# Hybrid decoder trunk on eight cores: states loaded behind the first weights, RG weights two FFN units later, and a new written-out order

## The chip, the cores and the metric

One Trainium2 chip, all eight cores. Each core computes the whole two-layer trunk for one of the eight prompts and for 16 of the 128 running sequences, with all the weights; the cores exchange nothing. The metric is the device time of the slowest core, in microseconds. A core has TensorE (PE, matmuls), VectorE (DVE), ScalarE (ACT, table functions), GpSimd (POOL, which here only issues the weight DMAs) and SyncE (SP, which issues all other DMAs).

## What is computed

The reference, cut to what matters:

```python
def run_trunk(x, rg_conv_in, rg_h_in, sc_in):
    for i in range(2):
        hn = _rmsnorm(x, norm_mix_pre[i])
        if i == 0: m = _rglru_block(hn, ...)      # z = hn @ w_in (gate, xr); width-4 causal conv of xr;
                                                  # r, ig = sigmoid(block-diagonal matmuls); a = exp(-8 r softplus(-lam));
                                                  # h_t = a_t h_{t-1} + sqrt(1 - a_t^2) ig_t xc_t; m = (h * gelu(gate)) @ w_out
        else:      m = _shortconv_block(hn, ...)  # bg, cg, v = hn @ w_in; m = (bg * conv3(cg * v)) @ w_out
        x = x + _rmsnorm(m, norm_mix_post[i])
        f = (silu(h2 @ wg) * (h2 @ wu)) @ wd      # h2 = _rmsnorm(x, norm_ffn_pre[i]); d_ff = 2816
        x = x + _rmsnorm(f, norm_ffn_post[i])
```

The model width is 1024. A prompt has 16 + 2048 tokens and starts from zero states; a running sequence has four new tokens and starts from three stored states (conv, h, short conv).

## The kernel before

A core's 2128 tokens (2064 of the prompt, then 64 of the running sequences) are cut into six tiles of 354 or 355 tokens: three groups g of two tiles n. Channels lie on the partitions in eight chunks. A group goes through the stages RG (layer 0 mixer), out projection, FFN 0 (22 units of a gate and an up half, then a down projection of eight output chunks by 22 matmuls), short conv, out projection, FFN 1. While a group is in FFN 1 and its down projection, the RG stage of the next group runs between its units, so that PE has work while ACT and DVE do the long RG chain.

Weights do not fit in SBUF. They are 96 pieces per group of 512 KB in bf16, converted by the DMA from 1 MB of fp32, and pass through 14 slots (`WR`). `fetches()` (L108) gives the order of the 300 fetches, in which `RG_AT` (L41) says ahead of which FFN 1 unit the next group's RG weights stand; `FILLS` (L101) gives each fetch its slot. POOL goes through this list in order (L1122): for each fetch it waits until the readers of the slot's last content are done (`spent`, L445) and issues. In the first group the out projection and the first eight FFN units are fetched once for each tile.

The order of PE, ACT and DVE is written out step by step: `PE_ORDER`, `ACT_ORDER`, `DVE_ORDER` (L55, L76, L88) are strings in which each character takes the next step of one stream ("0" and "1" the main stages of the two tiles, "p" and "q" the first norm of the next group's tiles, "a" to "d" the RG projections, convs and activations by tile and parity of the block, "e" to "h" the gates, gelus and recurrences, "z" constants); in `PE_ORDER` a second character is the PSUM bank. `weave` (L218) walks the string. A planner outside the kernel made the strings; the tuples that the streams yield are its sort keys and do nothing at run time. All waits on semaphores follow from the data, so any order that respects them gives the same result, and a step that is not ready holds up everything behind it on its engine.

ACT's functions live in table sets, and a change of set is an instruction of its own (ACT_TABLE_LOAD), placed by the compiler according to the order of the activations.

At the start SP loads x of tile 0 in four parts, then `PST` (460 KB: 96 columns of states for each chunk, which the last tile alone reads, and 19 columns of norm weights, conv weights and biases, which are needed at once), then x of tile 1 once the first weight has landed (`moves`, L1144). POOL starts with the first weight when the second part of x is there.

Of the kernel before, what the change touches and what calls it, by code (L numbers as in the profile page):

```python
# [5 lines left out]
F32 = mybir.dt.float32  # L6
# [15 lines left out]
R_CONV, R_H, R_SC, R_NORM, R_RGCW, R_RGCB, R_GAB, R_GXB, R_LAM, R_SCW = 0, 48, 64, 96, 104, 108, 109, 110, 111, 112  # L22
NPST = 115
# [17 lines left out]
RG_AT = {2: (0, 1, 8), 6: (2, 3), 10: (4, 5, 9), 14: (6, 7)}  # L41
# [14 lines left out]
    "p0a2a3a0a1b2b3e4e5e6e7b0b1a2a3f4f5f6f7a2a3e4e5e6e7b0b1q2b0b1f4f5f6f7c2c3c0c1d2d3g4g5g6g7d0d1c2c3h4h5h6h70405060200010704"  # L56
    "c205d0g6g7g4g5d1c3d206d3h7h4h5h60001020307040506000112131714151612130700011405060203070001050416020307000106151412131715"
    "101114161213171510111416121317151011040602030705000114161213171510111416121317151011140602030705000104160203071500010406"
    "021307151011140612131715001104060203070500010402060305170004070102030605041017121113100517060401020305070016041112131517"
    "101614121103171510141316020701050207040105p0031217141611101512a017a1a2a30406050700021304e6e5e701e6131517161012q314151117"  # L60
    "1603001214131511101706c2c3140516c0c112g5g7g4g613b0b1150704060012f7f4f6f501b2d0d1b3171416d0h5a2h7h5a3h4d1070506141217e413"
    "10e4e7e51112130600141715a0a10602030400010607020513141011c20607c3c0c105b2g406g7g5g400b31102b0b1f7f5f4f6d2d30705d2d30406h7"
    "h5h40001h702131516100403070506011204101317051611141200130705160100071412130615011004070203060501000407020316050100060407"
    "021315111013161415171211101316141517121110131604050702010003060405070201000306041517121110131614151712010003060415171211"
    "000316141517120110031614151712110016131405170200010603040507020100060413050207030106001402050417111316121710151304010607"
    "020003041501161712101314151107161213171004010506040103051217p604101113151216a0a117a2a3040506e7e400e501e70203140506171011"
    "14q213171015111614c217c310050102050106c2c3g4g5g7g6b0b1b2b3140517d0d1161213141517f6101211f613f4f5171016121411151317h610h4"
    "02h6h511d2d3a0a114a2a317c0c1e61514e7020306050704020003060105070402101316c0g5g7g4g612e5c1e7030406b2b30507f40001f6f5f402b0"
    "b1d2d307d0d106h504h7h5h6020001030417050216070011031415121700161311040512070006031415111710120603140501070002060304050107"
    "001206030405010207100613141511121017161314151112101716131415110200070613141511020007060304050102000706130405011210171613"  # L70
    "041501121017161304051112101716031415011210171603141511021007031604050102000706030405021100060107030504020600111317151201"
    "040603050001071204161315101117121406131015161112171410030501130605020104060507101211141615131700120104060503070002010416"
    "050307000206111415131711100214060503070100120416151317111012041615131711101214160503070100020416151317111012040605030711"
    "101214160503171110121406150317111012141615171311"
)
ACT_ORDER = (  # L76
    "ppppppzeaqaaaaaabaaabbabfbeaaaqabbbqqbbbaaafbbbbbaabbbbcgcccccdcccdddhd000000c0000000000c00dddddc0g0ccc00dhddddcccccdddd"
    "d00001111110111111111100110101011000101111111111100001111111110000000000100000000000011011011110011111111011001001001100"
    "0000100110110000000000000000001101101100110110p0p10pp0111111111111111111e0110a11aaaa0qq10aa1q1q10a1a1a1101c1gccccccccc10"
    "b01bbbb0bbbbbfd1ddd1dddddha1a01daaaaaa10a1ae010000110gc00c0ccc0c0cc01bc00bbbbbbcbb0d000bfh000dd00dd0dddd1111d00010001000"  # L80
    "000000010101101101100111101111111101011111011101011001100001001111111111000000001111110000000000110000110010011011011111"
    "0011111110110010010011000010000110111100000000000000000011001100110110p10p0111pp1011111111111111ea0aaa1a10a110qaq1a01qq1"
    "aa11010c01gcccccfc01ccc1bdb11b1bbbbbbb111d1d1dd1ddhddd1aea1a00c00000011cccccaag0aaaaa0b0ccccb00000bb0bbbb00bbf00hd0d000d"
    "d00ddddd11000000000000000011d1001111011101100111101101101111111111110101010100110000101111111111001100000000000011100001"
    "110000110010011011011101011111101101101001001100000000101100001000000000000001110000111111001101000111111111111111111010"
    "100110001011100001111011111000111000000000011100001100100111111111111111111"
)
DVE_ORDER = (  # L88
    "zpppppppppzaaaaaaaabbbbbbbbeaaaaaaaaeeeeefbbbbbbbbeqqqqqqqqfffffcfccccccceedfdddddddfeeeccfffcccchgccqg0gg00ggd0000ddddd"
    "ddhhh00000000hghhggggghh0h0hh0001110011101001110111110010111111111110000111111110000100010000000010000000001110100001001"  # L90
    "100111000011010001100001111000010000111001011100010011110011111110000010011101011011p0ppp1110ppppppppp0111aaaaa11110aaa0"
    "111111110eqqqq1011qqq1q0q1qqqq1ee1e1eecccccccc011gbbbbbbbgbg01g01ggfddddddddfffff1aaaaaaa0ah1101hhehhh101eeeee01000011cc"
    "cc0ccccbbbbgbbbb0dddddfdgddgggg00fffff1h0000hhhhh00010000110000000011110100110011110001111011101001011111111110000000001"
    "111101100111100000000100000110000101010001100001110000111000111101100000000100001100011111111100010000111111110000000011"
    "11011110p1110ppp0ppppppppp111aaaaaaaa101110e0111111110qqqq101qqq1qqqqqee1ccccccc01ccc01e0eeqbbbbgbbbb1ddddd1ddddd1gg1g1g"
    "g1fff1f1ff1110h1aaaaaaaahh1chhhccc1c0ccccc00000011g0eb0bbbbbbbeeeeeggggg0fddfdddddddd00ffff0000h000hh0h0100hh11000000001"
    "111000111001101100011101101110001111111111001100000011101110011110000000010000000001100001101110000111000011000011000011"
    "000011001001000111111111111011001010001111111101111111100001010011111111111110111101111101101111011110111010001110111110"
    "01011100001111111100001111011001111000011111111111"
)  # L100
FILLS = (  # L101
    "0123456789abcd013542abcd789601abc3542d789601abc3542d789601abc3542d786901abc3542d786901abc357869abc432690ad1b32690ad57c48"
    "1b32690ad57c481b32690ad57c481b32690ad57c481b23609ad57c481b23609ad571b23c496ad523c8074ad523c18096b74ad523c10896b74ad523c1"
    "0896b74ad523c10869b74ad253c10869b74ad253c10869b74ad253c10869"
# [200 lines left out]
def build(TP):  # L305
# [13 lines left out]
    with ExitStack() as es:  # L319
# [86 lines left out]
        def pcol(c, r):  # L406
            return PST[:, c, r:r + 1]

# [872 lines left out]
```

## Time and profile before

| | us |
|---|---|
| median of three runs | 1534.47 (1532.18 to 1636.43) |
| the profiled execution | 1533.22 |
| its span, slowest core (core 1) | 1531.7 |
| span of its fastest core (core 4) | 1516.1 |
| PE busy | 1460.4 (95%) |
| DVE busy | 776.3 (51%) |
| ACT busy | 774.0 (51%) |
| DMA on the weight queue | 63.5% of 16 engines |

A busy PE is not PE at its peak: ends of matmuls are modelled, and a matmul at the lower clock level counts as busy for twice as long. Shares of busy time are averages over stages with different limits, so the rows below go by stretches.

### The profile page before, as it was taken

To read this page: it belongs to the slowest core of one execution; us is meant where nothing else is said; L and a number is where in the kernel's file an instruction comes from. 1 tells how busy PE (TensorE), PEld (TensorE's weight loads), DVE (VectorE), ACT (ScalarE), POOL (GpSimd) and SP (SyncE) were. 2 spreads that over 40 slices of the span, in tenths; PEclk is the share of its full clock that TensorE was granted. 3 is DMA by queue.
4 is the path that set the end of the run, shared out by engine and by line. 5 is a ranking of instruction groups with operands and counts; after the bars stand their busy time and mean duration, and the time that the engine had idled before them with its cause. 6 is when DMAs were issued, how large, how long until landed. Compare 5 with 4: busy or idle time off the path is not lost.

```text
span 1531.7 us, 24036 instructions; the slowest of 8 cores (1516.1 to 1531.7 us)
## 1 busy us (share of the span) xinstructions
PE 1460.4 (95%) x9410; PEld 920.4 (60%) x9410; DVE 776.3 (51%) x1362; ACT 774.0 (51%) x1283; POOL 158.7 (10%) x304
## 2 busy tenths in 40 slices
PE   4789999999999999999999999999999999999996
PEld 2445666665666656666666656665666666666664
DVE  4895321666676446421366776645642137763113
ACT  4897212445879475622334677667461233453122
POOL 2011110101110001010101101100101010100100
PEclk9999999999999999999999999999999999999998
DMA  9789793939796639784674966565859376573822
GB/s 191 125 136 168 119 159 48 151 42 162 130 152 102 97 85 198 132 144 77 111 124 85 175 119 110 94 116 134 147 121 163 63 123 107 95 126 59 151 53 88
DMA packets 48210, 183.01 MB, mean 119 GB/s; under 512 B 5344, under 2 KB 5344, under 8 KB 47584
## 3 DMA queue, kind: packets, MB, share of 16 engines
q0 software_dynamic: 43200, 157.31, 63.5%
q1 hardware_dynamic: 4896, 24.16, 4.7%
q8 instruction: 75, 1.23, 0.3%
q14 instruction: 39, 0.32, 0.1%
HBM read 329.58 MB, written 9.14 MB: 221 GB/s over the span
## 4 chain that ended last, share of the span: by engine, by line
PE 81%; DMA 10%; ACT 4%; DVE 2%; issue 1%; POOL 0%; POOLq 0%; SPq 0%; DVEq 0%
PE PS L140 81%; DMA WR<-wts 10%; ACT AR L140 3%; ACT L140 1%; DVE HNT L140 1%; DVE AR L140 1%; DVE Y L140 0%; ACT RSTD L140 0%; ACT SQ L140 0%; DVE X L140 0%; DMA X<-xin 0%; POOL WR L150 0%; ACT SIL L140 0%; DVE OST L140 0%; DVE G L140 0%
## 5 line engine op out<-in xcount | busy, mean ns | idle before, releaser
L140 PE MATMUL PS<-HNT,WR 128*128 128x355 bf16 (+4 forms) x6144 | 972.2, 318 | 36.2 <-DMA WR<-wts 18.9
L140 PEld LDWEIGHTS PS<-HNT,WR 128*128 128x128 bf16 x6144 | 603.5, 99 | 388.7 <-issue 28.5
L140 PE MATMUL PS<-AR,WR 128*128 128x355 bf16 (+1 forms) x2304 | 361.7, 313 | 4.0 <-ACT AR L140 2.4
L140 DVE TENSOR_TENSOR AR<-SIL,PS 128x355 bf16<-128x355 f32 (+1 forms) x264 | 137.2, 523 | 389.6 <-PE PS L140 350.1
L140 PEld LDWEIGHTS PS<-AR,WR 128*128 128x128 bf16 x2304 | 222.4, 97 | 132.4 <-DMA WR<-wts 3.3
L150 POOL DMA_DIRECT2D WR<-wts x300 | 158.5, 530 | 1323.0 <-PE PS L140 1288.2
L140 ACT ACTIVATE SIL<-PS 128x355 f32<-128x355 f32 (+1 forms) x264 | 121.8, 467 | 312.5 <-PE PS L140 285.1
L140 ACT ACTIVATE SQ<-PS 128x355 bf16<-128x355 f32 (+1 forms) x192 | 90.5, 471 | 233.3 <-PE PS L140 224.7
L140 ACT ACT_TABLE_LOAD x126 | 161.7, 1283 | 13.3 <-PE PS L140 9.0
L140 PE MATMUL PS<-G,WR 128*128 128x355 bf16 (+1 forms) x768 | 124.2, 319 | 9.3 <-DMA WR<-wts 7.0
L140 DVE TENSOR_TENSOR SQ<-SQ 128x710 bf16<-128x710 bf16 (+3 forms) x112 | 53.0, 473 | 142.8 <-ACT SQ L140 141.0
L140 PEld LDWEIGHTS PS<-G,WR 128*128 128x128 bf16 x768 | 75.6, 99 | 54.3 <-issue 8.0
L140 ACT ACTIVATE Y<-PS,PST 128x355 f32<-128x355 f32 (+1 forms) x192 | 107.0, 558 | 0.0
L140 DVE TENSOR_TENSOR Y<-Y,RSTD 128x1420 f32<-128x1420 f32 (+2 forms) x50 | 78.6, 1572 | 42.0 <-ACT RSTD L140 41.9
L140 DVE SCALAR_TENSOR_TENSOR HNT<-X,PST,RSTD 128x355 bf16<-128x355 f32 (+1 forms) x160 | 83.3, 583 | 32.4 <-ACT RSTD L140 32.3
L140 DVE SCALAR_TENSOR_TENSOR AR<-PS,PST,AR 128x355 f32<-128x355 f32 (+2 forms) x144 | 82.8, 575 | 4.4
L140 ACT ACTIVATE AR<-AR 128x710 f32<-128x710 f32 (+3 forms) x96 | 75.8, 793 | 14.4 <-DVE AR L140 12.8
L140 ACT ACTIVATE SQ<-X 128x1420 bf16<-128x1420 f32 (+2 forms) x42 | 55.9, 1330 | 43.4 <-DVE X L140 37.5
L140 DVE TENSOR_TENSOR X<-X,Y 128x1420 f32<-128x1420 f32 (+2 forms) x42 | 65.7, 1564 | 1.2
L140 DVE SCALAR_TENSOR_TENSOR AR<-AR,PST 128x355 f32<-128x355 f32 (+3 forms) x112 | 59.6, 533 | 9.9 <-ACT AR L140 7.8
L140 ACT ACTIVATE AR<-PS 128x357 f32<-128x357 f32 (+3 forms) x72 | 40.1, 558 | 35.3 <-PE PS L140 35.1
L140 ACT ACTIVATE AR<-AR,PST 128x355 f32<-128x355 f32 (+2 forms) x48 | 27.8, 579 | 57.1 <-DVE AR L140 57.1
(46 smaller groups left out, 449.4 us busy)
## 6 DMA issues: line engine op xcount, KB each, us to landing
WR<-wts POOLq DMA_DIRECT2D x300, 512.0 KB, 9.3
yout<-X SPq DMA_DIRECT2D x10, 710.0 KB, 10.9
Y<-xin SPq DMA_DIRECT2D x8, 710.0 KB, 9.0
HNT<-xin SPq DMA_DIRECT2D x4, 1420.0 KB, 11.4
X<-xin SPq DMA_DIRECT2D x4, 355.0 KB, 5.6
X<-xin SPq DMA_DIRECT2D x2, 710.0 KB, 13.4
yout<-X SPq DMA_DIRECT2D x4, 355.0 KB, 2.4
PST<-pst SPq DMA_DIRECT2D x1, 460.0 KB, 8.7
```

The costliest lines, as they stand in the source:

```text
L140: ins = make(*args, **kw)
L150: return self.e.dma_start(**kw)
```

## The change

States and rows become two tensors. `ROWS` (19 columns, 76 KB) takes the place of `PST` at the start; `STATES` (96 columns, 384 KB) is loaded by SP after x of tile 1 and after the 25th weight has landed, with a semaphore of its own that DVE waits for in the last tile. `RG_AT` moves each batch of RG weights two FFN 1 units back. The four strings are new. In the planner's keys of the first down projection tile 1's chunks follow tile 0's at a distance of six, so its first chunk stands between tile 0's last two; and its model of landings has changed, which is to be seen in the strings alone. No computing instruction is added or removed, and PE has 9410 matmuls before and after.

```diff
-R_CONV, R_H, R_SC, R_NORM, ... R_SCW = 0, 48, 64, 96, ... 112
-NPST = 115
+R_CONV, R_H, R_SC, NSTATE = 0, 48, 64, 96
+R_NORM, R_RGCW, R_RGCB, R_GAB, R_GXB, R_LAM, R_SCW, NROW = 0, 8, 12, 13, 14, 15, 16, 19
-RG_AT = {2: (0, 1, 8), 6: (2, 3), 10: (4, 5, 9), 14: (6, 7)}
+RG_AT = {4: (0, 1, 8), 8: (2, 3), 12: (4, 5, 9), 16: (6, 7)}
 PE_ORDER = (
-    "p0a2a3a0a1b2b3e4e5e6e7b0b1a2a3f4f5f6f7a2a3e4e5e6e7b0b1q2b0b1f4f5f6f7c2c3c0c1d2d3g4g5g6g7d0d1c2c3h4h5h6h70405060200010704"
+    "p0a2a3a0a1b2e4b3e5e6e7b0a2a3q4f5f6b1f7f4a2a3e5b0e6e7e4b1b2b3c0c1f5f6f7f4c0c1g5g6d2g7g4d3d0d1c2c3h5h6h7h4050001g6g7g4g502"
...
 ACT_ORDER = (
-    "ppppppzeaqaaaaaabaaabbabfbeaaaqabbbqqbbbaaafbbbbbaabbbbcgcccccdcccdddhd000000c0000000000c00dddddc0g0ccc00dhddddcccccdddd"
+    "ppppzppeaaqaaabaqaaaaqqabfbbbeaaaabbbbbbaaaaacbfbbgbccccbbbbdbcccccdhddd00c0000cc00c000000c0000ddddd0ccc0cc00dghdddddddd"
...
 FILLS = (
-    "0123456789abcd013542abcd789601abc3542d789601abc3542d789601abc3542d786901abc3542d786901abc357869abc432690ad1b32690ad57c48"
+    "0123456789abcd013542abcd879601abc3542d879601abc3542d879601abc3542d876901abc3542d876901abc35426901dc835401dc5401dcab72683"
...
                     ins.then_inc(proj_mm[n], 1)
-                    yield at + (n, 0, m)
+                    yield (g, 2, m + 6 * n, n) if st == 1 else at + (n, 0, m)
...
-                            step.up(dve.tensor_copy(XRS[:, :, 0:3], PST[:, c, R_CONV:R_CONV + 48].rearrange("p (s t) -> p s t", t=3)))
+                            dve.wait_ge(states_in, 16)
+                            step.up(dve.tensor_copy(XRS[:, :, 0:3], STATES[:, c, R_CONV:R_CONV + 48].rearrange("p (s t) -> p s t", t=3)))
...
-                sp.dma_start(out=PST[:, :, :], in_=pst[:, :, :]).then_inc(pst_in, 16)
+                sp.dma_start(out=ROWS[:, :, :], in_=rows[:, :, :]).then_inc(rows_in, 16)
                 yield (0,)
                 sp.wait_ge(*landed(order[0]))
                 for h in range(2):
                     sp.dma_start(out=X[:, 1, 4 * h:4 * h + 4, :], in_=xin[1, :, 4 * h:4 * h + 4, :]).then_inc(x_in[1][h], 16)
                     yield (0,)
+                sp.wait_ge(*landed(order[24]))
+                sp.dma_start(out=STATES[:, :, :], in_=states[:, :, :]).then_inc(states_in, 16)
+                yield (0,)
```

## Rows read from the trace of the kernel before

**Rows 1.** Cores: span and mean granted clock of TensorE.
```profile
core 1: 1531.7 us, clock 0.986
...
core 4: 1516.1 us, clock 0.991
```

**Rows 2.** Windows: stretch, length, busy and count by engine, granted clock, DMA share, GB/s.
```profile
160.00:1519.65 1359.65, 1339.62 (x8716) 850.91 (x8714) 660.42 (x1176) 655.99 (x1104) 137.25 (x260) 0.99 0.66 115
170.00:330.00 160.00, 160.00 (x1052) 102.50 (x1050) 62.86 (x109) 48.03 (x95) 17.95 (x34) 1.00 0.73 110
```

**Rows 3.** Waits of PE, 160 to 1519 us: total, times, longest.
```profile
PE PS L140 <- DMA WR<-wts: 16.6, 11, 3.5
PE PS L140 <- DVE HNT L140: 1.4, 8, 0.2
PE PS L140 <- ACT AR L140: 0.9, 1, 0.9
PE PS L140 <- ACT SQ L140: 0.5, 2, 0.3
```

**Rows 4.** Timeline of PE: start, us, matmuls, and the idle time before them.
```profile
368.31 7.92 PE L140 MATMUL PS<-HNT,WR 128*128 128x355 bf16 x40 [2.73 <-DMA WR<-wts]
...
918.80 9.01 PE L140 MATMUL PS<-HNT,WR 128*128 128x355 bf16 x48 [2.40 <-DMA WR<-wts]
...
1398.82 8.67 PE L140 MATMUL PS<-HNT,WR 128*128 128x354 bf16 x56 [0.66 <-DMA WR<-wts]
```

**Rows 5.** Windows around two of the stalls and around 888 us.
```profile
366.00:372.40 6.40, 4.09 (x17) 2.22 (x18) 1.52 (x4) 2.31 (x4) 0.00 (x0) 0.74 1.05 179
...
888.00:898.00 10.00, 8.85 (x41) 4.31 (x40) 6.25 (x13) 9.88 (x11) 0.00 (x0) 0.83 0.30 118
...
1068.80:1075.60 6.80, 3.30 (x12) 1.64 (x12) 0.87 (x2) 1.42 (x4) 0.53 (x1) 0.75 0.87 188
```

**Rows 6.** Timeline of PE at the start.
```profile
27.54 4.27 PE L140 MATMUL PS<-HNT,WR 128*128 128x358 bf16 x16 [3.23 <-DMA WR<-wts]
...
35.17 5.05 PE L140 MATMUL PS<-HNT,WR 128*128 128x355 bf16 x32 [2.15 <-DMA WR<-wts]
...
45.42 3.92 PE L140 MATMUL PS<-HNT,WR 128*128 128x355 bf16 x16 [3.98 <-DMA WR<-wts]
```

**Rows 7.** Windows of the start.
```profile
17.00:49.40 32.40, 22.28 (x114) 12.54 (x115) 20.13 (x36) 14.88 (x22) 2.13 (x4) 0.89 1.03 191
49.40:124.20 74.80, 61.34 (x355) 35.04 (x353) 65.77 (x102) 72.41 (x108) 9.39 (x18) 0.93 0.81 129
124.20:160.00 35.80, 34.11 (x221) 21.40 (x222) 18.68 (x29) 22.46 (x38) 4.34 (x9) 1.00 0.97 156
```

**Rows 8.** Chain that ended last: start, us, what; two weight landings.
```profile
351.45 16.72 DMA WR<-wts
...
1392.63 6.06 DMA WR<-wts
```

**Rows 9.** Page, DMA queues and issues: count, KB each, us to landing.
```profile
q1 hardware_dynamic: 4896, 24.16, 4.7%
...
WR<-wts POOLq DMA_DIRECT2D x300, 512.0 KB, 9.3
...
PST<-pst SPq DMA_DIRECT2D x1, 460.0 KB, 8.7
```

**Rows 10.** Table loads: group of the page, then rows of ACT's timeline.
```profile
L140 ACT ACT_TABLE_LOAD x126 | 161.7, 1283 | 13.3 <-PE PS L140 9.0
...
114.18 1.28 ACT L140 ACT_TABLE_LOAD   x1
115.47 1.26 ACT L140 ACTIVATE AR<-AR,HC 128x355 f32<-128x355 f32 x2
...
124.15 0.47 ACT L140 ACTIVATE SIL<-PS 128x355 f32<-128x355 f32 x1
```

More of the change, by code:

```diff
@@ L60 @@
[L60 to L67, printed above, removed]
@@ new lines @@
+    "161710140112131516171014111213151617000401021315161710141112131516170004010203050607000401120305060700040112131516171014"
+    "111203150617101411021315061700040201030506070002040115030600050702010403000615121711151304000211160705141013120116171514"
+    "10131211161714050012031117161415101213011706040500010203070604p5000102130706040500a2a311171614a0a1q51217e6e413e6e4000106"
+    "14121017111316141512c0c117c216c314g5g7g610g41115171610141112131517060004010203060500070401120306151017141112131615100704"
@@ new lines @@
+    "010203060500b207b3b0b10416d2d3f5d0f7f4f6d105h7a2a3a0h4h6h5a102e7e4e6e50307c2c304c0b2b3g6g5g7g4c106b0b1d2f5f7d304f6f5d0d1"
+    "12h7h6h5h413021700010605040307121001160514131711120015161413171001020506040307000112050604030700010502061403070001050206"
+    "030710141115121610131714110502060013171411151216101317141115121610130704111512060003071411151216101317141115121600030704"
+    "010512060003070401050216001317141105121600130704050102060003070504011602000607030501040206001715131117121405060100130705"
@@ L313, in build @@
     wts = nc.dram_tensor("wts", [W_ALL, 128, SLOT], F32, kind="ExternalInput").ap()
-    pst = nc.dram_tensor("pst", [128, KC, NPST], F32, kind="ExternalInput").ap()
+    rows = nc.dram_tensor("rows", [128, KC, NROW], F32, kind="ExternalInput").ap()
+    states = nc.dram_tensor("states", [128, KC, NSTATE], F32, kind="ExternalInput").ap()
     yout = nc.dram_tensor("yout", [NGRP * NTILE, 128, KC, W], F32, kind="ExternalOutput").ap()
@@ L329, in build @@
         SIL = sb("SIL", [128, NTILE, W])
-        PST = sb("PST", [128, KC, NPST])
+        ROWS = sb("ROWS", [128, KC, NROW])
+        STATES = sb("STATES", [128, KC, NSTATE])
         OST = sb("OST", [128, KC, NOUTST])
@@ L406, in pcol @@
         def pcol(c, r):
-            return PST[:, c, r:r + 1]
+            return ROWS[:, c, r:r + 1]
         banks = Banks()
@@ L708, in shortconv @@
                     yield (g, 3, n, c)
-                    act.wait_ge(pst_in, 16)
+                    act.wait_ge(rows_in, 16)
                     act.wait_ge(cv_done[n], v)
@@ L804, in constants @@
             def constants():
-                LAMV, T0 = PST[:, :, R_LAM], TMPV[:, 0, :]
-                act.wait_ge(pst_in, 16)
+                LAMV, T0 = ROWS[:, :, R_LAM], TMPV[:, 0, :]
+                act.wait_ge(rows_in, 16)
                 act.activation(out=T0, in_=LAMV, func=AF.Abs).then_inc(lam_done, 1)
@@ L934, in shortconv @@
                         dve.wait_ge(out_state, out_count.value)
-                        step.up(dve.tensor_copy(CS[:, :, 0:2], PST[:, c, R_SC:R_SC + 32].rearrange("p (s t) -> p s t", t=2)))
+                        dve.wait_ge(states_in, 16)
+                        step.up(dve.tensor_copy(CS[:, :, 0:2], STATES[:, c, R_SC:R_SC + 32].rearrange("p (s t) -> p s t", t=2)))
                         step.up(dve.tensor_copy(CS[:, :, 2:6], CV[:, 2 + tp:2 + tp + NSC].rearrange("p (s t) -> p s t", t=ST)))
@@ L1072, in rg @@
                         dve.wait_ge(state_step, state_count.value)
-                        state_count.up(dve.tensor_tensor(TMP16[:, :, :], a0, PST[:, cs, R_H:R_H + NS], op=ALU.mult))
+                        dve.wait_ge(states_in, 16)
+                        state_count.up(dve.tensor_tensor(TMP16[:, :, :], a0, STATES[:, cs, R_H:R_H + NS], op=ALU.mult))
                         dve.wait_ge(state_step, state_count.value)
@@ L1100, in constants @@
             def constants():
-                LAMV, T0, T1 = PST[:, :, R_LAM], TMPV[:, 0, :], TMPV[:, 1, :]
-                dve.wait_ge(pst_in, 16)
-                dve.tensor_scalar(HGB[:, 0, :], PST[:, :, R_GAB], 0.5, None, op0=ALU.mult).then_inc(hgb_done, 1)
-                dve.tensor_scalar(HGB[:, 1, :], PST[:, :, R_GXB], 0.5, None, op0=ALU.mult).then_inc(hgb_done, 1)
+                LAMV, T0, T1 = ROWS[:, :, R_LAM], TMPV[:, 0, :], TMPV[:, 1, :]
+                dve.wait_ge(rows_in, 16)
+                dve.tensor_scalar(HGB[:, 0, :], ROWS[:, :, R_GAB], 0.5, None, op0=ALU.mult).then_inc(hgb_done, 1)
+                dve.tensor_scalar(HGB[:, 1, :], ROWS[:, :, R_GXB], 0.5, None, op0=ALU.mult).then_inc(hgb_done, 1)
                 dve.tensor_scalar(T1, LAMV, -1.0, 0.0, op0=ALU.mult, op1=ALU.max).then_inc(const_set, 1)
@@ L1260 @@
             f(state_sconv[0, s0:s1]).reshape(NS * 2, D),
+        ], axis=0)
+        rows = np.concatenate([
             f(norm_mix_pre), f(norm_mix_post), f(norm_ffn_pre), f(norm_ffn_post),
@@ L1264 @@
         ], axis=0)
-        assert pst.shape == (NPST, D), pst.shape
+        assert rows.shape == (NROW, D) and states.shape == (NSTATE, D)
         in_maps.append({"xin": tile_layout(x, TILES, W), "wts": wts,
-                        "pst": np.ascontiguousarray(pst.reshape(NPST, KC, 128).transpose(2, 1, 0))})
+                        "rows": np.ascontiguousarray(rows.reshape(NROW, KC, 128).transpose(2, 1, 0)),
+                        "states": np.ascontiguousarray(states.reshape(NSTATE, KC, 128).transpose(2, 1, 0))})
     res = run_bass_kernel_spmd(nc, in_maps, core_ids=list(range(N_CORES)))
```

78 lines of the change are left out of this document (39 added, 39 removed).

## The prediction, made before the changed kernel was run

> **What bounds the kernel now.** I read the cores first. The profiled execution took 1533.2 us, 1.3 us under the median of the runs shown (1534.47), and its slowest core spans 1531.7 us; the same program spans 1516.1 us on core 4 [rows 1]. So up to 16 us hang on something that is not the amount of work. The busy table puts TensorE (PE) at 95%, which could be read as "nothing to gain". I therefore took a stretch in which PE waits for nothing: 1052 matmuls in 160.00 us, 152.1 ns each, at a granted clock of 1.00 [rows 2]. From 160 us to the last matmul (1519.65 us) there are 8716 matmuls in 1359.65 us [rows 2]. At 152.1 ns they need 1325.7 us. So 34.0 us are lost after 160 us, and the reader should see where:
>
> - Waits for weights: 16.6 us, 11 waits, the longest 3.5 us [rows 3].
> - [...] A quarter of 6.4 to 6.8 us is 1.7 us, four times: 6.7 us.
> - The rest, 34.0 - 16.6 - 6.7 = 10.7 us: 2.8 us of short waits on VectorE (DVE) and ScalarE (ACT) [rows 3], 1.7 us from the 0.83 clock of 888 to 898 us [rows 5], and some 6 us of slightly long steps that no row names.
>
> Before 160 us it is different. PE waits three times for weights (3.23, 2.15, 3.98 us) up to 45.42 us [rows 6]. Then ACT is the bound: from 49.4 to 124.2 us it is busy 72.41 of 74.80 us, with DVE close behind at 65.77 [rows 7]. The DMA engines are at 1.03 and 0.97 of their time before and after that stretch, and at 0.81 within it.
>
> **Why weights come late.** A weight is fetched when its slot's last reader is done, and POOL takes its list in order. For each fetch I counted, in the written-out order, the matmuls from the point at which POOL can issue it to its first use: its lead. In the old order 20 of the 286 fetches that wait for a slot have a lead under 50 matmuls (7.6 us at 152.1 ns), five under 40. The fetch issued at 1392.63 us has 40, 6.1 us; its landing took 6.06 us and PE stalled 0.66 us [rows 4, 8]. The stall at 368.31 is of another kind: a lead of 96 (14.6 us), but a landing of 16.72 us, because three RG weights of the next group, issued just before it, and the next group's x were in front of it, with the DMA engines full (1.05) [rows 5, 8].
>
> **The change, part by part.**
>
> *States out of the front.* Of the 460 KB of PST [rows 9], 96 of 115 columns (384 KB) go; 76 KB stay. SP's queue moved 24.16 MB in 4.7% of the span, 72 us, or 2.98 us per MB [rows 9], so 384 KB cost 1.2 us of all engines. Bounds: 0 (the weights were not behind it) and 8.7 us (its whole landing). I take 1.2, since the engines are full there [rows 7]: the three weight waits end 1.2 us earlier. Besides, the third of these weights (the gate half of block 2) is now first used after 112 matmuls instead of 104, eight matmuls (1.2 us) done under the wait. Together 2.4 us.
>
> *States put back* behind the 25th weight. SP's next transfer is x of the next group, which waits for the end of the short conv stage, so nothing queues behind that wait; the new wait on DVE stands in the last tile alone, so nothing waits there either. What it takes is 1.2 us of DMA time. If the gap before 124 us (0.81 [rows 7]) takes it, nothing; if it falls among the FFN weights (0.97), whose leads are 75 to 91 in the new order, the full 1.2. I take 0.6.
>
> *Planned order of ACT.* Grouping its functions as Exp+Ln, Exp+Tanh, Gelu+Tanh, Silu+Tanh (Square, Copy, Identity everywhere) and counting a load wherever the set must change, the old order gives 126 table loads, the number in the row [rows 10]; the new one gives 94. In the ACT-bound stretch 12 become 8, at 1.283 us each: 5.1 us. With the 2.4 us that is 7.5. Upper bound: DVE leaves 74.80 - 65.77 = 9.0 us; lower bound 0, where one of the three others holds the stretch. With ACT down to 67.3 us and DVE at 65.8, both are nearly full, so I take 6.0.
> [...]
>
> *RG weights two units later, new slots, new PE order.* The count of matmuls is the same, 9410. The leads are not: none under 57 (8.7 us), one under 60, 8 under 70, 18 under 80, where the old order had 5, 23, 26 and 30 under 40, 60, 70, 80. The five long stalls: the weight of 368.31 goes from 96 to 238 matmuls, that of 564.07 from 53 to 119, of 918.80 from 56 to 129, of 1072.40 from 38 to 95, of 1398.82 from 40 to 104. Against the median landing of 9.3 us [rows 9] the short ones of 57 to 77 (8.7 to 11.7 us) are just enough, against 16.72 us not. So of 16.6 us I take 15.0 (bounds 8 and 16.6), and with the four long stalls their 6.7 us of low clock (bounds 3.4 and 6.7).
> The late RG weights cost nothing: their leads are 292 matmuls (44 us) and more.
> [...] The row says that early issue of one weight made another late: 16.72 us behind the RG weights. [...]
>
> *Tile 1 in tile 0's down projection.* In the new order tile 1's first chunk stands between tile 0's last two in the first group. The old first down projection lies in the stretch without a wait [rows 2], and those of the other groups wait for weights alone, so the interleaving itself is worth 0: what covers the norm of tile 0 there is tile 1's projection, before as after. If that cover were gone, Ln, Exp and eight normalised chunks (some 5 us) would show three times.
>
> *Rest.* Of the 10.7 us I take 2.0: in the 50 activations from 882 us on, where ACT is busy 9.88 of 10 us after 888 [rows 5], 16 loads become 10. The 12 us after the last matmul stay.
>
> **Sum.** 6.0 - 0.6 + 15.0 + 6.7 + 2.0 = 29.1 us; 1533.2 - 29.1 = 1504.1 us.
>
> **Rivals.**
> 1. *The start gives nothing*, the change doing there not what it says. ACT has less to do, but DVE (65.77 us of work) or the weights hold the stretch. For it: DMA at 0.97 from 124 us on; against it: 0.81 before. Without 5.4 us: 1509.5.
> 2. *One or two of the short leads are missed.* 18 weights with under 80 matmuls; one that lands in 16.7 us instead of 9.7 costs 7.0 + 1.7 = 8.7 us. Against: most stand where only FFN weights move. 1513 to 1521.
> 3. *The same for four or more*, because all leads were evened out and any crowded queue now hits several: four are 34.8 us, 1539, slower than before; over 2% slower from seven on. The fourth decides.
> 4. *Nothing is left of the stalls.* All 16.6 us, the 9.0 us that DVE allows, and 8 of the 10.7: 1.6 + 3.0 + 6.0 = 10.6 more, 1493.5.
> [...]
>
> **How the numbers follow.** Forecast 0.52 (own range 1498 to 1510), rival 1: 0.15, 2: 0.15, 3: 0.05, 4: 0.13. The range of 1494 to 1521 us takes in the forecast, the first two rivals and half of the fourth, 0.88; without either end it would fall under 0.8. Two per cent, about what a measurement of this kernel can tell from no change, is 1503.8 us: just the forecast. Below it lie half of the forecast and rival 4, 0.39, and a little of rival 1 where the later stalls go altogether, 0.42 in all; above 1565 us lies 0.03, the worse half of rival 3; the rest, 0.55, is within 2%.
>
> **What would show it.** Right: waits of PE for weights after 160 us under 4 us; granted clock of 1.00 from 160 us to the end; 94 table loads; the cores closer together than 15.6 us; the first Silu of the FFN at about 118.7 us instead of 124.15 [rows 10]. Wrong at the start: ACT waiting for DVE or PE before that Silu. Wrong later: waits for weights in new places behind a landing over 9.7 us, or PE waiting for normalised chunks or RG output at a group's turn, where the chain from tile 0's last gate to the out projection has 99 matmuls (15 us) instead of 137 in the first turn.

## The result, and the profile after

The changed kernel takes 1516.28 us (median of four runs, 1514.91 to 1517.59); the kernel before, run beside it, 1536.65 us. Medians, here and below, are of all runs, while ratios leave out the slow ones, such as the 1636.43 us among the four of the kernel before, whose other three have a median of 1534.47. The ratio is 0.9865, 95% interval 0.9817 to 0.9914: a gain that is clear of 1 and under 2%. The forecast was 1504 us, the range 1494 to 1521. The profiled execution took 1514.9 us, 18.3 us less than that of before; 29.1 were forecast.

Cores of the changed kernel (span, mean granted clock), against [rows 1]:

```profile
core 0: 1505.6 us, clock 0.991
core 1: 1511.7 us, clock 0.990
...
core 6: 1513.3 us, clock 0.989
```

They lie within 7.7 us (15.6 before), and the slowest is now core 6. I read core 1 on, so that like stands against like. Windows of core 1 (columns as in [rows 2]), against [rows 2, 5, 7]:

```profile
160.00:1499.60 1339.60, 1332.15 (x8724) 849.94 (x8721) 659.71 (x1176) 620.40 (x1076) 137.27 (x260) 1.00 0.67 116
170.00:330.00 160.00, 160.00 (x1052) 102.49 (x1051) 61.33 (x106) 47.22 (x94) 17.96 (x34) 1.00 0.68 108
17.00:49.40 32.40, 23.06 (x120) 12.69 (x119) 18.60 (x33) 16.15 (x23) 2.12 (x4) 0.89 1.03 188
49.40:121.60 72.20, 57.26 (x343) 33.50 (x341) 65.61 (x100) 66.46 (x104) 8.99 (x17) 0.93 0.83 135
121.60:160.00 38.40, 34.19 (x221) 21.25 (x220) 20.63 (x31) 22.21 (x38) 4.75 (x9) 1.00 1.01 164
...
372.40:382.00 9.60, 7.79 (x35) 3.88 (x36) 9.24 (x13) 7.00 (x11) 0.00 (x0) 0.82 1.01 229
888.00:898.00 10.00, 10.00 (x67) 6.42 (x66) 8.56 (x17) 7.75 (x12) 1.58 (x3) 1.00 0.44 76
1068.80:1075.60 6.80, 6.80 (x47) 4.36 (x45) 6.28 (x5) 3.83 (x7) 1.00 (x2) 1.00 1.03 169
```

Two things are to be seen. After 160 us there are 8724 matmuls in 1339.60 us; at 152.1 ns they need 1326.9, so 12.7 us are lost where 34.0 were. And 8724 is eight more than before: at 160 us the changed kernel is eight matmuls (1.2 us) *behind* the old one. In the mean of the eight cores the two are level there, 8722 matmuls left before and 8721 now. The whole gain is late; by 160 us the start has given nothing.

Waits of PE on core 1 from 160 to 1519 us, against [rows 3]:

```profile
PE PS L140 <- ACT AR L140: 2.7, 2, 1.4
PE PS L140 <- ACT SQ L140: 2.4, 4, 1.6
PE PS L140 <- DVE HNT L140: 1.6, 5, 0.9
PE PS L140 <- DMA WR<-wts: 0.5, 1, 0.5
```

The weight waits are gone (16.6 to 0.5 us; on the eight cores 8.3 to 17.1 before and 0 to 0.5 now); short waits on ACT and DVE have grown. Three stretches of PE's timeline on core 1 (start, us, matmuls, idle before): the first and the third weight wait of the start, against [rows 6], then the FFN of group 0, then where the stall of 368.31 [rows 4] had been:

```profile
30.17 2.55 PE L140 MATMUL PS<-HNT,WR 128*128 128x358 bf16 x8 [6.31 <-DMA WR<-wts]
...
46.97 2.60 PE L140 MATMUL PS<-HNT,WR 128*128 128x355 bf16 x16 [1.16 <-DMA WR<-wts]
...
145.52 2.60 PE L140 MATMUL PS<-HNT,WR 128*128 128x355 bf16 x16 [2.70 <-DMA WR<-wts]
148.27 2.60 PE L140 MATMUL PS<-HNT,WR 128*128 128x355 bf16 x16 [0.15 <-DMA WR<-wts]
151.71 2.60 PE L140 MATMUL PS<-HNT,WR 128*128 128x355 bf16 x16 [0.85 <-DMA WR<-wts]
...
158.48 6.71 PE L140 MATMUL PS<-HNT,WR 128*128 128x355 bf16 x43 [0.51 <-DMA WR<-wts]
...
373.34 0.33 PE L140 MATMUL PS<-SQ,ONES 128*128 128x355 bf16 x1 [1.59 <-ACT SQ L140]
...
374.66 0.33 PE L140 MATMUL PS<-HNT,WR 128*128 128x355 bf16 x1 [0.17 <-DVE HNT L140]
...
376.16 10.02 PE L140 MATMUL PS<-HNT,WR 128*128 128x355 bf16 x54 [0.17 <-DVE HNT L140]
```

At the start the weights come no earlier than before: the third wait ends at 46.97 us where it ended at 45.42 (means of the eight cores 46.6 and 46.2). The waits in the FFN, 4.2 us, are what the start's gain ran into. The last ones are new: the norm ahead of the second FFN, whose eight chunks PE takes one by one. Table loads and the first Silu, against [rows 10]:

```profile
L140 ACT ACT_TABLE_LOAD x94 | 120.6, 1283 | 6.0 <-PE PS L140 2.5 <-PEq L311 1.1 <-DVE AR L140 0.7
...
121.60 0.47 ACT L140 ACTIVATE SIL<-PS 128x355 f32<-128x355 f32 x1
```

94 loads, as counted; from 49.4 us to the first Silu it is 8 where it was 12. The grouping of the functions behind that count is borne out by the traces. The trace has ACT's operations in their order, and the written order tells the function of each. What stands between one load and the next is, in all 126 runs of the kernel before and all 94 of this one, on every core, from one of the four groups alone: Exp with Ln in 38 and 37 of them, Gelu with Tanh in 13 and 14, Silu with Tanh in 8 and 9, Exp with Tanh in 6 and 1, a single one of these functions in 61 and 33; Square, Copy, Identity and the one Abs stand among them without a load of their own. The same count gives 122 loads for one order of the experiments below and 98 for two others, and their traces have 122, 98 and 98. The first Silu is at 121.60 and not at the 118.7 of the forecast; in the mean of the eight cores it went from 125.2 to 121.9.

### The profile page after: what moved, and what is told of

It reads as the page before. It is cut to its first block, busy times and chain, and to the rows that moved or that the text cites. A ratio compares the mean times of both kernels' runs of the same rounds, so it can differ in the third digit from the quotient of the medians.

```text
span 1513.3 us, 24015 instructions; the slowest of 8 cores (1505.6 to 1513.3 us)
## 1 busy us (share of the span) xinstructions
PE 1453.4 (96%) x9410; PEld 920.0 (61%) x9410; DVE 776.7 (51%) x1362; ACT 734.6 (49%) x1251; POOL 158.7 (10%) x304
## 4 chain that ended last, share of the span: by engine, by line
PE 89%; DMA 5%; DVE 4%; ACT 1%; issue 1%; POOL 0%; SPq 0%; DVEq 0%; POOLq 0%; ACTq 0%
PE PS L140 89%; DMA WR<-wts 3%; DVE AR L140 2%; DMA Y<-xin 1%; DVE Y L140 1%; DVE X L140 1%; DVE HNT L140 0%; ACT AR L140 0%; DMA X<-xin 0%; ACT L140 0%; ACT RSTD L140 0%; POOL WR L150 0%; ACT SQ L140 0%; DVE G L140 0%; ACT Y L140 0%
## 5 line engine op out<-in xcount | busy, mean ns | idle before, releaser
L140 DVE TENSOR_TENSOR Y<-Y,RSTD 128x1420 f32<-128x1420 f32 (+2 forms) x50 | 78.7, 1574 | 80.3 <-ACT RSTD L140 80.3
L140 ACT ACTIVATE Y<-PS,ROWS 128x355 f32<-128x355 f32 (+1 forms) x192 | 107.3, 560 | 0.0
L140 DVE SCALAR_TENSOR_TENSOR HNT<-X,ROWS,RSTD 128x355 bf16<-128x355 f32 (+1 forms) x160 | 82.6, 585 | 15.7 <-ACT RSTD L140 15.7
L140 DVE SCALAR_TENSOR_TENSOR AR<-PS,ROWS,AR 128x355 f32<-128x355 f32 (+2 forms) x144 | 82.8, 575 | 4.5
L140 DVE SCALAR_TENSOR_TENSOR AR<-AR,ROWS 128x355 f32<-128x355 f32 (+3 forms) x112 | 59.6, 534 | 24.9 <-ACT AR L140 22.9
L140 ACT ACTIVATE AR<-PS,HGB 128x355 f32<-128x355 f32 (+1 forms) x96 | 48.7, 559 | 23.0 <-PE PS L140 22.4
```

The costliest lines, as they stand in the source:

```text
L140: ins = make(*args, **kw)
```

## Experiments

Three chips ran them, four kernels each; ratios are to the kernel before on the same chip. Of these chips the third alone also ran the changed kernel, so a time from the other two can be held against it only by its ratio. "Lead" is, as in the prediction, matmuls from the point at which a fetch can be issued to its first use. Slots were given out by one rule, that which reproduces both kernels' `FILLS`: the next fetch takes the slot whose last reader comes first.

**One part alone, or one half.** First the states, in the kernel before:

```diff
+ROWS, STATES in place of PST, STATES behind the 25th weight   (orders, FILLS, RG_AT as before)
```

> The kernel before with one part of the change: the states apart from the rows and loaded behind the 25th weight; all orders, slots and the RG weights' places are the old ones. Theory (the DMA engines are full at the front and again in the FFN): the first weights land about 1 us earlier, the FFN weights about 1 us later, and the time moves by less than 2 us; the weight waits after 160 us stay at about 16.6 us. Rival (the 384 KB were what held the start): the first Silu comes 2 us or more earlier and the whole kernel with it, 1531 us or less against 1533. Rival (the states hurt in the middle): PE waits more than before for the weight that it needs near 148 us, and the kernel is 2 to 3 us slower.

1538.68 us, ratio 0.998 (0.995 to 1.001). Weight waits after 160 us on core 5 are 17.0 us (17.1 before), so nothing changed there. Nor do the first weights land about 1 us earlier, as the theory had it: the third wait of the start ends at 46.5 us against 46.2 (means of the eight cores). The part moves the whole by less than can be measured.

```diff
-RG_AT = {2: (0, 1, 8), 6: (2, 3), 10: (4, 5, 9), 14: (6, 7)}
+RG_AT = {4: (0, 1, 8), 8: (2, 3), 12: (4, 5, 9), 16: (6, 7)}      # kernel before, FILLS by the rule
```

> The kernel before with another part of the change alone: the RG weights two units later in the fetch list, and the slots given out by the same rule as before for that list; the order of PE, ACT and DVE is the old one. Counted in the order written out, this lengthens the lead of the weights of the stalls at 368.31 (96 to 144 matmuls) and 918.80 (56 to 105), and leaves those of 564.07 (53), 1072.40 (38) and 1398.82 (40) as they were. Theory (a stall is a lead that is shorter than the landing): the first two stalls go, the other three stay; weight waits after 160 us fall from 16.6 to about 10 us, the time by 2.73 + 2.40 us and two stretches of low clock of 1.7 us, 8.5 us, to about 1525 us. Rival (the RG weights and x in front of the queue are what makes all landings late): all five go, waits under 4 us, about 1510 us. Rival (the place of the RG weights does nothing, the late gain is that of the planned order alone): 1533 us, all five stay.

1534.67 us, ratio 0.997 (0.994 to 1.001): not the 8.5 us of the theory. The stall of 918.80 went, as expected; that of 368.31 did not, and PE's timeline on core 6 shows why:

```profile
367.82 3.37 PE L140 MATMUL PS<-HNT,WR 128*128 128x355 bf16 x21
375.34 2.53 PE L140 MATMUL PS<-HNT,WR 128*128 128x355 bf16 x8 [4.16 <-DMA WR<-wts]
```

The wait has moved by two units with the RG weights. Unit 2's weight is in time; unit 4's, now behind three RG weights, was issued at 359.5, landed at 375.2, and PE waited 4.16 us (4.86 on core 1). In all, the weight waits after 160 us are 7.1 to 18.3 us on the eight cores. So moving the RG weights alone lets another weight pay; what was missing is lead behind them. In the changed kernel unit 4's weight has 174 matmuls instead of 80 (counted in the order; core 6 issues it at 357.6 us, it lands at 367.8, and its first use is at 385.9).

```diff
 # e_start_new: new orders up to the last gate of group 0's first FFN, old ones behind it
 # e_late_new:  old orders up to there, new ones behind it       (both: the changed kernel's code and RG_AT, FILLS by the rule)
```

> The changed kernel with the old order behind the first FFN: the order of PE, ACT and DVE is the new one up to the last gate of group 0's first FFN, and the old one from there on; states, RG weights and the rule for the slots are as in the changed kernel. Table loads counted in the order: 122. Theory (the start's gain is given back before 160 us, and the late gain needs the new PE order, since 19 leads are under 50 matmuls here and none in the changed kernel): the first Silu comes 2 to 5 us earlier than in the kernel before, PE reaches its 700th matmul no more than 1 us earlier, weight waits after 160 us are some 10 us, the time is that of the kernel with only the RG weights moved, some 1525 us. Rival (the start gives what the prediction had, 5.4 us): 1519 us. Rival (the late gain does not need the order): 1511 us.

1531.63 us, 0.997 (0.993 to 1.001). First Silu at 121.28 on core 1 (mean of the eight 122.2), weight waits after 160 us 9.0 us there and up to 13.8 on the others.

> The changed kernel with the old order up to the last gate of group 0's first FFN, and the new order from there on; states, RG weights and the rule for the slots are as in the changed kernel. Table loads counted: 98. Theory: the first Silu is where it was before (124 us on core 1, 129 on core 6), no weight wait after 160 us, and the time is within 2 us of the changed kernel's, 1513 to 1518 us, since what the new start wins is lost again by 160 us. Rival (the new start is worth 5 us): 1520 us. Rival (the gain is spread over all parts and each half gives about half): 1524 us.

1517.01 us, 0.985 (0.980 to 0.990), with the first Silu at 128.46 on core 1 (mean of the eight 125.4, as in the kernel before) and at most 0.2 us of weight waits after 160 us. Half of the change is the whole of it: with the old start the kernel has the ratio of the changed one (0.9865). The two rivals, a start worth 5 us and a gain spread over all parts, fall. The forecast of 1525 for the other half was too good, as was that of the RG weights.

**The late gain.** The changed kernel with nothing but slots exchanged:

```diff
-FILLS = ( ...                                     # slot that falls free first, for every fetch
+FILLS = ( ...                                     # for four weights the one that falls free last before lead 40
```

> The changed kernel with nothing but slots exchanged: four of the five weights that stalled before (those of 368.31, 564.07, 918.80 and 1398.82) get the slot that falls free last, so that their leads go back from 238, 119, 129 and 104 matmuls to 43, 47, 40 and 40. Orders, table loads and the place of the RG weights stay. Theory (a stall is a lead shorter than the landing): PE waits again for these four, 1 to 4 us each, with a stretch of low clock after some of them; weight waits after 160 us go from under 1 to about 8 us, the time up by 6 to 16 us, to 1522 to 1532 us. Rival (the late gain comes from the fewer table loads or from the order of the work itself): 1516 to 1518 us.

1553.30 us, ratio 1.009 (1.006 to 1.011), slower than the kernel before, with all orders and table loads of the changed one. Part of that time is the lower clock on this chip, which stretches behind the new stalls lower further (0.50 from 387.5 to 397.5 and from 411.3 to 418.0 us on core 6): core 0 spans 1549.9 us at a mean granted clock of 0.973, core 6 1527.3 us at 0.984, and the first profile of the changed kernel has 0.987 to 0.991. The weight waits are not: 17.8 to 26.1 us after 160 us on the eight cores, where the changed kernel has 0 to 0.5. Core 6, waits of PE, then its timeline:

```profile
PE PS L140 <- DMA WR<-wts: 18.4, 5, 11.4
```

```profile
393.45 4.59 PE L140 MATMUL PS<-HNT,WR 128*128 128x355 bf16 x16 [11.39 <-DMA WR<-wts]
...
412.37 3.13 PE L140 MATMUL PS<-HNT,WR 128*128 128x355 bf16 x10 [4.88 <-DMA WR<-wts]
```

That the late gain hangs on the leads is shown: nothing else differs, and the waits are back. The size was off: four waits of 1 to 4 us were expected, and the 11.39 us fell on a weight whose slot I had not touched, five places behind one that I had. Unit 2's weight, held back to 367.3 us, landed at 373.0 in time. But POOL goes in order, so eleven more weights, five RG weights among them, were issued right behind it, from 367.9 to 374.1, and landed one after another until 412.2. Of the other three shortened leads two show waits of 1.2 to 1.5 us on cores 0, 2 and 4 (one of them on core 7 too), the third 0.6 us at most; on core 6 all three weights are in time.

**The new wait at 373 us.**

```diff
 PE_ORDER, ACT_ORDER, DVE_ORDER, group 0: tile 0's out projection m0..m7, its norm and the next norm
-   behind tile 1's short conv c7           (as planned)
+   among tile 1's short conv c2..c7        (as in group 2); tile 1's norm one matmul group later
```

> The changed kernel with the order of one stretch of group 0 made like that of group 2: the last five chunks of tile 0's short conv projection, their norm and the norm ahead of the second FFN stand among tile 1's short conv (chunks 2 to 7) and not behind it, on PE, ACT and DVE, and tile 1's norm stands one group of matmuls later. Banks and slots for that order. In the changed kernel PE waits at 373 to 381 us (core 6) for that norm and its eight normalised chunks: 27 matmuls take 7.9 us instead of 4.1, on every core. Theory (that loss is a chain of norm, Ln, Exp and eight chunks that nothing covers, laid bare when the weight wait there went): the stretch passes without a wait, 3 to 4 us less, 1512 to 1513 us, and no low clock near 377. Rival (some other wait stood ready behind it, an activation or a weight): the time stays within 1.5 us of 1516.

1531.85 us, 0.995 (0.994 to 0.997). The wait went, and worse ones took its place (core 4; PE, then DVE):

```profile
366.11 1.56 PE L140 MATMUL PS<-G,WR 128*128 128x355 bf16 x6 [2.00 <-DVE G L140]
368.98 0.48 PE L140 MATMUL PS<-G,WR 128*128 128x355 bf16 x1 [1.30 <-DVE G L140]
371.84 11.29 PE L140 MATMUL PS<-G,WR 128*128 128x355 bf16 x57 [2.39 <-DVE G L140]
```

```profile
360.29 4.08 DVE L140 SCALAR_TENSOR_TENSOR HNT<-X,ROWS,RSTD 128x355 bf16<-128x355 f32 x8 [3.57 <-ACT RSTD L140]
```

DVE now waits 3.57 us in its written order for the norm, behind it stand the taps of tile 1's short conv, and tile 1's projection waits for their output. In group 2 the same order leaves no wait for `G`; that tile 0's FFN follows there is the likely reason, and was not tried. The rival had the mechanism, another wait that stood ready. Its time and the theory's cannot be judged here, since the changed kernel did not run on this chip.

**The lost start.** The changed kernel with one edit in the fetch list:

```diff
+    out += [(0, W_FF0 + j, 0) for j in range(JF, JF + 6)]        # units 8..13 of FFN 0 ...
     for g in range(NGRP):                                        # ... ahead of tile 1's copies of units 0..7
```

> The changed kernel with one edit in the fetch list: the weights of units 8 to 13 of group 0's first FFN, first used from matmul 606 on, are fetched ahead of the eight second copies for tile 1, first used from matmul 710 on; the slots are given out by the same rule. Orders of PE, ACT and DVE unchanged. In the changed kernel the weight of unit 8 has a lead of 75 matmuls and PE waits for it, 2.70 us on core 1 (145.52) and 3.56 us on core 6 (147.78); here its lead is 203, that of the second copies 211 to 227. Theory (the start's gain is given back because that weight stands behind copies that are used 100 matmuls later): no wait of PE for a weight from 60 to 200 us, matmul 700 some 3 to 5 us earlier (core 6: 163.8 to about 159.5), the kernel at 1511 to 1513 us. Rival (all DMA engines are the bound of this stretch, in whatever order): the wait moves to a second copy between 160 and 180 us, and the time stays at 1516. Rival (the states, loaded at 110 us, are what is in front of it): the wait stays, about 1 us shorter.

1529.95 us, 0.994 (0.993 to 0.996), not the 1511 to 1513 of the theory. PE's waits from 60 to 200 us on core 2, the changed kernel first, then this one:

```profile
PE PS L140 <- ACT AR L140: 5.8, 4, 3.9
PE PS L140 <- ACT SQ L140: 4.8, 2, 3.0
PE PS L140 <- DMA WR<-wts: 3.2, 1, 3.2
```

```profile
PE PS L142 <- ACT AR L142: 6.2, 3, 4.6
PE PS L142 <- ACT SQ L142: 4.0, 2, 2.2
```

The weight wait is gone and has not gone elsewhere; nor does any other core wait for a weight there. From 122 to 160 us core 2 does 244 matmuls instead of 218, with the DMA engines at 0.97 instead of 1.03; but cores 6 and 7, at a granted clock of 0.81 in these 38 us, do 209 and 210 where they did 216 and 229. So the order of the fetches makes the wait. What it is worth is not shown here, since the two ran on different chips and the clock is lower on this one. With both edits:

> Both edits together (units 8 to 13 fetched ahead of the second copies; the norm of tile 0 in group 0 among tile 1's short conv). Theory: the two losses lie 230 us apart and add up, 7 to 9 us less than the changed kernel: 1507 to 1509 us; a ratio to the kernel before of about 0.981 to 0.982. Rival (one of them only moves the wait): 1511 to 1513 us.

1533.18 us, 0.996 (0.994 to 0.997), not 1507 to 1509: no weight wait on core 6 from 60 to 1500 us, but 6.2 us of waits for DVE's output as in the run above.

None of the ratios on that second chip reached the 0.9865 that the changed kernel had. So the changed kernel itself ran on the third chip:

> The changed kernel itself, unchanged, so that the others of this call can be held against it on one chip. It spans 1513.3 us at a granted clock of 0.987 to 0.991 in the profile shown with the result. The kernels with the fetch order and with the norm moved (e_order, e_norm, e_both, e_short) had, on another chip, pairs of cores at half clock for 5 to 15 us at a time with no wait of PE ahead of it. Theory A (that belongs to the chip): there the changed kernel has them too and takes some 1530 us, and where it does not have them, 1515 to 1518 us. Theory B (it belongs to those orders): 1515 to 1518 us on any chip, while the other kernel of this call with a new fetch order has those stretches again.

1530.99 us, 0.992 (0.989 to 0.995). Its cores, and a stretch without any wait on cores 0 and 4:

```profile
core 0: 1530.3 us, clock 0.970
...
core 4: 1510.9 us, clock 0.990
```

```profile
278.80:285.70 6.90, 6.90 (x40) 4.13 (x38) 4.00 (x10) 3.21 (x7) 1.59 (x3) 0.81 1.03 161
...
278.80:285.70 6.90, 6.90 (x47) 4.40 (x46) 4.63 (x11) 3.75 (x7) 1.59 (x3) 1.00 1.03 151
```

Same program, same chip: core 0 does 40 matmuls where core 4 does 47, at a granted clock of 0.81, with PE busy throughout before and in it. Theory A holds, with 0.81 in the rows and not the half clock that the expectation speaks of. In this run cores 0 to 3 set the time; cores 4 to 7 have no such stretch, so what follows is read on them. There the changed kernel spans 1510.9 to 1511.5 us, where its first profile had 1506.9 to 1513.3.

```diff
-    out = [(0, u, 0) for u in (0, 1, 8, 2, 4, 3, 9, 6, 5, 7)]
+    out = [(0, u, 0) for u in (0, 1, 2, 8, 3, 4, 5, 9, 6, 7)]    # and units 8..13 ahead of the copies
```

> The changed kernel with the fetch list of group 0 in the order of first use: the first ten weights as 0, 1, 2, 8, 3, 4, 5, 9, 6, 7 (before: 0, 1, 8, 2, 4, 3, 9, 6, 5, 7), and units 8 to 13 of the first FFN ahead of tile 1's second copies, as in the run with only that edit. Orders of PE, ACT and DVE unchanged. The weights land one after the other, 3 to 5 us apart, so the one that PE waits for at matmul 40 lands some 5 us earlier, the one at matmul 112 some 7 us earlier. Theory (the weights hold the start up to matmul 112, DVE's convolutions behind it only follow): matmul 112 and with it the first Silu 3 to 6 us earlier, no weight wait at matmul 606, and 7 to 9 us less in all than the changed kernel on the same chip. Rival (DVE holds the start whatever lands): the first Silu within 1 us of the changed kernel's, and 3 to 4 us less in all, from matmul 606 alone. Rival (both are eaten by a lower granted clock): within 2 us of the changed kernel.

```profile
core 4: 1505.9 us, clock 0.987
core 5: 1501.2 us, clock 0.991
core 6: 1503.8 us, clock 0.989
core 7: 1503.3 us, clock 0.991
```

Mean of cores 4 to 7: 1503.6 against 1511.2 us, 7.6 less; over all executions in which these cores kept their clock 1503.2 (six) against 1509.9 (four). The first Silu is at 118.6 against 121.5, 2.9 less; no wait for a weight on these cores from 50 us on. Core 5 from 110 to 160 us, the changed kernel first, then this one:

```profile
110.00:160.00 50.00, 46.28 (x301) 28.93 (x300) 32.13 (x50) 32.95 (x52) 7.39 (x14) 1.00 0.94 150
```

```profile
110.00:160.00 50.00, 50.00 (x330) 32.08 (x328) 31.02 (x48) 31.77 (x53) 6.87 (x13) 1.00 0.90 148
```

Same chip, same clock, same work on ACT and DVE: here the order of the fetches alone is worth it. The theory holds on these cores (its 3 to 6 us for the first Silu just missed). The kernel's time does not show it, 1530.16 us against 1530.99, as the third rival had it, since cores 0 to 3 set it at their lower clock (1509.2 to 1526.3 us at 0.972 to 0.982 in this profile).

**What holds the start.** One engine's work taken away, the other's put back:

```diff
                         for k in range(3):
+                            if g == 0 and k == 0:      # one of four taps of the RG conv left out
+                                yield hot; continue
```

> The changed kernel without the oldest of the four taps of the RG convolution in group 0: 16 operations of DVE of 0.586 us, 9.4 us of its work before the first FFN, are left out, so the convolution there is that of three taps. All else is as it was. In the chain that ends last, DVE's convolutions fill most of 52.5 to 76.7 us and 106.4 to 111.3 us; nine of the operations left out stand in these stretches, 5.4 us. Theory (after the table loads went, DVE holds the start): the first Silu 4 to 6 us earlier than in the changed kernel of the same call. Rival (ACT still holds it, as the prediction had it): within 1 us. Rival (the weights hold it): within 1 us, and PE waits longer for weights.

```diff
                     act.wait_ge(hc_done, 1)
+                    if g == 0 and blk == 2:            # two table loads each
+                        act.activation(out=DUM[:, n, :], in_=HC[:, :], func=AF.Silu)
```

> The changed kernel with four of the eight table loads put back: a small Silu of 8 columns ahead of the Exp of block 2 of each tile in group 0, which costs two loads each (98 in the order instead of 94), 4 x 1.283 us = 5.1 us more for ACT before the first FFN. Theory (DVE holds the start, and ACT has some 8 us of idle time there): the first Silu of the FFN comes 0 to 2 us later. Rival (ACT holds the start, the step of the prediction): 4 to 5 us later.

First Silu of core 5 in the changed kernel, without the taps, and with the loads:

```profile
120.77 0.47 ACT L140 ACTIVATE SIL<-PS 128x355 f32<-128x355 f32 x1
```

```profile
120.72 0.47 ACT L140 ACTIVATE SIL<-PS 128x355 f32<-128x355 f32 x1
```

```profile
125.69 0.47 ACT L140 ACTIVATE SIL<-PS 128x355 f32<-128x355 f32 x1
```

Means of cores 4 to 7: 121.5, 119.9 and 126.1, with the four cores of a run 2.0 to 3.4 us apart. (The times, which cores 0 to 3 set, are 1531.03 us and, from a single execution, 1534.48.) Taking 9.4 us of work from DVE is worth 1.6 us, and nothing on core 5: less than the theory's 4 to 6, more than the rivals' 1, and no more than that scatter. Putting 5.1 us on ACT costs 4.6. My theory that DVE holds the start falls; ACT's chain does, as the prediction had it, but not alone. The fetch list in order of first use, with the work of ACT and DVE unchanged, brought the first Silu 2.9 us earlier: the chain starts from the weights, and their order holds part of the start too.

## Why the prediction was right, and where it was wrong

The term that failed is the start, "so I take 6.0". ACT did what the step says: it is busy 66.46 us where it was 72.41, with four loads less. Yet the first Silu came 2.6 us earlier on core 1 (3.4 in the mean of the eight cores), for two reasons. First, "the three weight waits end 1.2 us earlier" did not happen: the third ends at 46.97 us where it ended at 45.42 (means 46.6 and 46.2), and at 46.5 with the states alone. Of the bounds that the step gave, 0 and 8.7 us, it is 0. Second, from the end of that wait to the first Silu it is 74.6 us instead of 78.7 on core 1: 4.1 less (3.8 in the mean) of the 6.3 that the loads (5.1) and the eight matmuls under the wait (1.2) should have given. The step bounded the gain by DVE's sum (9.0 us of room) and so read two sums of busy time as if the rest could be filled, while ACT now idles 5.7 of 72.20 us. The run without taps does not make DVE's sum the limit, the run with loads puts ACT's chain on the path, and the run with the fetches in order of first use puts the weights in front of it. Which link took the other 2.2 us was not measured.

What was left was then lost by 160 us, in a place that the prediction passed by. The same 221 matmuls before 160 us take 38.40 us instead of 35.80. The weights of the FFN land about 3.2 us apart, as DMA at 1.01 allows, whatever the first Silu does (unit 8's at 145.4 instead of 144.3 us on core 1, 145.3 and 145.7 in the mean of the eight), so an earlier FFN waits longer for them: 4.2 us against 1.2. The prediction quoted the 0.97 and the leads of 75 to 91 there, and used them for the states only. Rival 1 named both mechanisms, "DVE or the weights hold the stretch", and had 0.15; behind the first Silu it was the weights, in the order in which they were queued.

The late part was right. Weight waits: 16.1 us gone, 15.0 taken. Low clock: the 6.7 us of the forecast are read from windows of the kernel before. Within each of the four stretches of 6.4 to 6.8 us the granted clock is 0.50 for 3.4 us, which makes the 0.74 or 0.75, and 1.00 around them; for the first (columns as in [rows 2]):

```profile
369.10:372.40 3.30, 3.30 (x13) 1.70 (x12) 0.00 (x0) 2.17 (x3) 0.00 (x0) 0.50 1.04 174
...
372.50:376.00 3.50, 3.50 (x25) 2.25 (x24) 3.18 (x7) 0.47 (x1) 0.00 (x0) 1.00 1.04 169
```

In that trace the starts of matmuls of 128x355 that follow each other without idle time lie 294 ns apart at 0.50 (71 pairs) and 152 ns at 1.00 (5295), so 3.4 us at 0.50 lose the work of 1.7. In the changed kernel the stretches at 0.74 or 0.75 and the one of 888 us are at 1.00, one of 0.82 has come (372.4 to 382.0): 6.7 us, as taken, by the same quarter of each stretch. (PE idles in part of these stretches. By their 17, 13, 17 and 12 matmuls in 4.09, 3.18, 4.11 and 3.30 us of busy time, against 152.1 ns each, the four cost 5.7 us, so the term was some 1 us too large and what no row names below too small.) The rest: 3.7 us more of short waits, which the term of 2.0 did not have, and 2.2 us less that no row names. Together 16.1 + 6.7 - 3.7 + 2.2 = 21.3 us, 23.7 forecast. That lead is the cause is shown by the run with the slots alone (17.8 to 26.1 us of weight waits). The leads were counted too long: from the issues in the trace of core 1 23 of 286 were under 50 matmuls before and six are now, the shortest 39 (issued at 891.6, landed at 897.4, used at 897.6 us), where the count had none under 57. What decides is the lead against its own landing, 5.8 us there. And the step laid the gain on "RG weights two units later, new slots, new PE order" in one breath. The first alone moves a wait to another weight; with the new order behind the first FFN added the waits go. That order with the RG weights in their old places was not tried.

"The interleaving itself is worth 0" was not tried alone. Its price, "if that cover were gone", came at another place: in group 0 tile 1's projection now stands ahead of tile 0's second FFN, and PE waits for a norm at 373 us. The section had looked at the first down projection only.

Issuing a weight early has two sides in these runs: three RG weights issued early made another late, and one weight issued late held up eleven behind it, for two of which PE waited 11.39 and 4.88 us.

In sum, core 1: start 5.4 (6.0 - 0.6) forecast, -1.2 measured (0 in the mean of the eight cores); late 23.7 and 21.3; the slowest core is now another, 1.6 us behind. 29.1 becomes 18.4 between the spans. The outcome is rival 1 with additions: its 1509.5, the 1.2 us by which core 1 is behind at 160 us, 2.4 us missed late, and a new slowest core. The forecast missed by 12 us; the range held because it had room for that rival. Of the five signs three held: weight waits under 4 us, 94 loads, cores 7.7 us apart. The clock is 1.00 but for the norm at 373 us, and the first Silu missed by 2.9 us.

## What to carry to other kernels

Count a fetch's lead in work, and look at what stands in front of it in the same queue: here a weight that was held back landed in time itself, and stalls of 11.39 and 4.88 us fell on others behind it, so queue by first use. A gain at the front is worth only what the next fixed arrival lets through: here a first Silu that came 2.6 us earlier left PE 1.2 us behind at 160 us. Follow it past the stage in which it is made, and measure a stretch from the arrival that starts it. Two engines that are both nearly full are a chain, not two bounds: 5.1 us put on one cost 4.6 here, and 9.4 us taken from the other gave 1.6 at most.

## What the runs showed of the hardware

The granted clock of 0.81 was not expected. In the profiles of the kernel before and of the changed one that were taken first, no core shows it. In the later run of the changed kernel cores 0 to 3 all have it around 278.8 to 285.7 us (0.81, 0.82, 0.84 and 0.85 over these 6.90 us), in a stretch in which PE had not waited, and it goes again while PE is as busy. It is neither of the two levels that those first profiles have, 1.00 and 0.50: on cores 0 to 3 of this run the starts of matmuls of 128x355 without idle time between them lie 183 ns apart at it (1747 pairs), 152 at 1.00 and 294 at 0.50. In the stretch named, 40 matmuls in 6.90 us are 173 ns each, where core 4 has 147 (both with its edges in them). It does not always take four cores; a little later cores 0 and 1 have it and cores 2 and 3 do not (cores 0 and 2):

```profile
300.30:306.30 6.00, 6.00 (x34) 3.59 (x33) 5.13 (x10) 2.77 (x5) 0.00 (x0) 0.81 0.45 79
...
300.30:306.30 6.00, 6.00 (x42) 3.84 (x40) 5.20 (x11) 2.79 (x6) 0.00 (x0) 1.00 0.00 0
```

It takes from the gain: the changed kernel is 1.35% faster in the first measurement and 0.8% in this one, where cores 0 to 3 of the kernel before run at 0.975 to 0.987 and those of the changed one at 0.970 to 0.981. On cores 4 to 7 the mean span falls by 12.5 us there (1522.4 to 1509.9), on cores 0 to 3 by 8.3 (1532.8 to 1524.5). Cores 4 to 7, with the same work, keep 1.00 in both stretches. Why some chips and cores have it and others not stays open.
